# Griffin-style layer with its recurrent pair spread over three slots, transposes moved, and weight loads spread

## The edit

The recurrent pair of slot t now lies over three slots. The branch projection and the convolution stay in slot t. The gate projection, the LRU gates, tanh, silu, decay and its square go to slot t + 1, the multiplier, product and scan to t + 2, and `XC` gets a third buffer. `keep_h` goes from VectorE to ScalarE. The transposes and `ut` of a block come one slot after its scaling, with a second buffer for the scaled block; ScalarE's squares write their unused output to another place. An output block makes its second half first, and only the first half waits for `ut`. The history taps of the convolution are made for two pairs at a time, every second slot. The `rstd` of blocks 16 to 20 goes from GpSimd to ScalarE. The rest of layer 0's input weights come in another order; layer 1's weights are issued in slots 5 to 11 and no longer in 2 to 5, the first residual rows in slots 3 to 6 and no longer in 0 to 3.

```diff
-        XC, A2M, TR, SG, TI = [pair(0), pair(1)], pair(3), [pair(4), pair(2)], [pair(5), pair(6)], pair(7)
+        XC, A2M, TR, SG, TI = [pair(0), pair(1), EXTP[:, :, 31:]], pair(3), [pair(4), pair(2)], [pair(5), pair(6)], pair(7)
...
+        def scaled(b):
+
+            return FN[:, 512:1024].bitcast(BF16) if b % 2 and b < 22 else XS[:, :]
+
+        def junk(b):
+
+            if b < 4:
+                return XS0[b]
+            if b < 22:
+                return FN[:, 0:512].bitcast(BF16)
+            if b == 22:
+                return WK[:, 7695:8207].bitcast(BF16)
+            return A2M[:, 0, :].bitcast(BF16)
+
...
-                src = XS0[b] if b < 4 else XS[:, :]
+                src = XS0[b] if b < 4 else scaled(b)
...
-                    if outs_before(b - 4):
-                        e.wait_ge(dve_res, outs_before(b - 4))
+                    if b > 9:
+                        e.wait_ge(dve_res, b - 9)
...
-                for half in range(2):
+                for half in (1, 0):
+                    if bank is PO and half == 0:
+                        e.wait_ge(dve_ut, min(o + LAG + 5, NB))
...
             for t in range(2 * NP):
                 inproj(t, 0, 0)
                 inproj(t, 1, 0)
-                if t == 0:
-                    transposes(4)
+                if 0 < t <= NP:
+                    lru_gates(t - 1, 0)
+                if t <= NP:
+                    transposes(t + 4)
+                if 0 < t <= NP:
+                    inproj(t - 1, 0, 1)
+                    inproj(t - 1, 1, 1)
+                    lru_gates(t - 1, 1)
                 sample(t)
                 if t >= LAG:
                     out(t - LAG)
-                inproj(t, 0, 1)
-                if t < NP:
-                    lru_gates(t, 0)
-                    inproj(t, 1, 1)
-                    lru_gates(t, 1)
-                else:
+                if t >= NP:
+                    inproj(t, 0, 1)
                     inproj(t, 1, 1)
                     grouped(t)
-                for b in blocks(t)[-1:]:
-                    transposes(b)
+                    for b in blocks(t):
+                        transposes(b)
...
+            def keep_h(t):
+                j = t % 4
+                e.wait_ge(dve_scan, 2 * t + 2)
+                e.activation(out=HSTp[:, 2 * j:2 * j + 2, :], in_=XC[t % 3][:, :, T - 1:T], func=AF.Copy).then_inc(act_hst, 1)
...
+            e.wait_ge(pool_init, 2)
+            e.activation(out=SETC[:, 0:1], in_=NEGH[:, 0:1], func=AF.Exp).then_inc(act_set, 1)
...
             for t in range(2 * NP):
                 if t < NP:
+                    if t > 2:
+                        keep_h(t - 3)
                     if t:
+                        for b in blocks(t):
+                            square(b)
+                            rstd(b)
+                    conv_tap(t, 0)
+                    if t == 0:
+                        e.wait_ge(ld_wi, 16)
+                        e.activation(out=W_i[:].rearrange("p n j -> p (n j)"), in_=XR[3][:, :], func=AF.Copy).then_inc(act_w, 1)
+                    elif t > 1:
+                        multiplier(t - 2)
+                    conv_tap(t, 1)
+                    if t == 0:
+                        for b in blocks(t):
+                            square(b)
+                            rstd(b)
+                        e.wait_ge(dve_der, 6)
+                    else:
+                        tanhs(t - 1, 0)
+                        silu(t - 1)
+                        tanhs(t - 1, 1)
                         decay(t - 1)
-                    conv_tap(t, 0)
-                    for b in blocks(t)[:1]:
-                        square(b)
-                        if b < NP:
-                            rstd(b)
-                    conv_tap(t, 1)
-                    if t:
-                        multiplier(t - 1)
-                    else:
-                        e.wait_ge(dve_der, 6)
-                        square(5)
-                        rstd(5)
-                    tanhs(t, 0)
-                    silu(t)
-                    tanhs(t, 1)
                 else:
                     if t == NP:
+                        keep_h(t - 3)
+                    if t < NP + 2:
+                        multiplier(t - 2)
+                    if t == NP:
+                        keep_h(t - 2)
...
-            def keep_h(t):
-                j = t % 4
-                e.wait_ge(dve_scan, 2 * t + 2)
-                h = XC[t % 2][:, :, T - 1:T]
-                e.tensor_tensor(out=HSTp[:, 2 * j:2 * j + 2, :], in0=h, in1=h, op=ALU.max).then_inc(dve_hst, 1)
...
             for t in range(2 * NP):
+                if 2 <= t < NP + 2:
+                    bterm(t - 2)
+                    scan(t - 2)
+                if t <= NP and t % 4:
+                    ut(t + 4)
+                if t < NP:
+                    conv(t, 0)
+                if 0 < t <= NP and t % 4 == 0:
+                    ut(t + 4)
+                if t < NP:
+                    conv(t, 1)
+                if t == 0:
+                    ut(4)
+                if LAG <= t < NP:
+                    residual(t - LAG)
                 if 0 < t <= NP:
                     vmul(t - 1)
-                if t < NP:
-                    conv(t, 0)
-                    if t == 0:
-                        ut(4)
-                    conv(t, 1)
-                else:
+                if t >= NP:
                     pooled(t, 0)
                     pooled(t, 1)
                     sample(t)
                 if t > NP + LAG + 1:
                     final(t - LAG - 2)
-                if t >= LAG:
+                if t >= NP:
                     residual(t - LAG)
                 if t > NP:
                     gate_z(t - 1)
-                if 0 < t <= NP:
-                    bterm(t - 1)
-                    scan(t - 1)
-                for b in blocks(t)[-1:]:
-                    ut(b)
-                if 0 < t <= NP:
-                    keep_h(t - 1)
+                if t >= NP:
+                    for b in blocks(t):
+                        ut(b)
...
-                cs = slice(2 * j, 2 * j + 2)
+                j, n = t % 4, 5 * (t // 2)
+                cs = slice(2 * j - 2, 2 * j + 2)
...
+                if b == 4:
+                    e.wait_ge(pe_tr, 1)
+                elif b > 22:
+                    e.wait_ge(pe_tr, b)
+                elif b > 5:
+                    e.wait_ge(pe_tr, b - 1)
+                e.tensor_scalar(out=scaled(b), in0=XN[b % 2][:, :], scalar1=SS[:, b % 4:b % 4 + 1], scalar2=0.0,
                                 op0=ALU.mult, op1=ALU.add).then_inc(pool_xs, 1)
...
-            w_in_dma(0, 0, 0)
-            w_in_dma(0, 0, 1)
             e.wait_ge(ld_wr, 16)
             e.tensor_copy(out=W_r[:].rearrange("p n j -> p (n j)"), in_=XR[2][:, :]).then_inc(pool_w, 1)
-            e.wait_ge(ld_wi, 16)
-            e.tensor_copy(out=W_i[:].rearrange("p n j -> p (n j)"), in_=XR[3][:, :]).then_inc(pool_w, 1)
+            w_in_dma(0, 0, 0)
             w_in_dma(0, 1, 0)
-            w_in_dma(0, 1, 1)
             for t in range(2 * NP):
-                if 0 < t <= NP:
+                if t == 0:
+                    cast(t, 0)
+                    w_in_dma(0, 0, 1)
+                    cast(t, 1)
+                    w_in_dma(0, 1, 1)
+                    scale(4)
+                    scale(5)
+                elif t < NP:
+                    scale(t + 5)
+                    if t > 1:
+                        gate_h(t - 2)
+                    cast(t, 0)
                     a_squared(t - 1)
-                if t == 0:
-                    scale(4)
-                    cast(t, 0)
                     cast(t, 1)
-                    scale(5)
-                    history_taps(t)
-                elif t < NP:
-                    cast(t, 0)
-                    if t + 5 < NP:
-                        scale(t + 5)
-                    cast(t, 1)
-                    if t + 5 >= NP:
-                        rstd(t + 5)
-                        scale(t + 5)
-                    if t + 4 < NP:
+                    if t + 4 < NP and t % 2:
                         history_taps(t)
                 else:
+                    if t < NP + 2:
+                        gate_h(t - 2)
                     if t == NP:
+                        a_squared(t - 1)
                         hist_in(t)
...
-                if 0 < t <= NP:
-                    gate_h(t - 1)
...
-                if t == 0:
+                if t == 1:
                     w_out_dma(0, 0)
                     w_out_dma(0, 1)
-                elif t == 2:
-                    w_in_dma(1, 0, 0)
-                    w_in_dma(1, 0, 1)
-                elif t == 3:
-                    w_in_dma(1, 1, 0)
-                    w_in_dma(1, 1, 1)
-                elif t == 4:
+                elif 5 <= t < 9:
+                    w_in_dma(1, (t - 5) // 2, (t - 5) % 2)
+                elif t == 9:
```

(85 more changed lines are left out.)

47 lines of the change are left out of this document (20 added, 27 removed).

## The computation

```python
D_MODEL = 1024; SEQ = 2048; DEPTH = 2          # layer 0: recurrent, layer 1: pooling
def recurrent_layer(x, ...):
    xb, gate = jnp.split(rmsnorm(x, g) @ w_in, 2, axis=-1)
    xc, new_buf = causal_conv(xb, conv_buf, conv_w, conv_b)      # 4 taps
    r  = sigmoid(blockdiag(xc, w_r) + b_r); ig = sigmoid(blockdiag(xc, w_i) + b_i)
    log_a = -8 * r * softplus(-lam); a = exp(log_a)
    h_t = a_t * h_{t-1} + sqrt(1 - a_t**2) * ig_t * xc_t         # a scan over time
    return x + (h * silu(gate)) @ w_out
def pool_layer(x, ...):
    xb, gate = jnp.split(rmsnorm(x, g) @ w_in, 2, axis=-1)
    z = (grouped(causal_mean(xb) - xb, w_grp) + b_grp) * scale
    return x + (z * silu(gate)) @ w_out
# y = rmsnorm(pool_layer(recurrent_layer(x)))
```

## Where the time went without the edit

| | before |
|---|---|
| median of 3 runs | 512.22 us (511.63 to 546.01) |
| profiled execution, its own time | 513.47 us |
| span of the slowest core (core 5) | 511.9 us |
| spans of the eight cores | 506.5 to 511.9 us |
| busy PE, DVE, ACT, POOL | 83%, 77%, 60%, 50% of the span |
| the same from 160 to 180 us (layer 0) | 17.37, 18.72, 17.78, 14.16 of 20 us |

### One profiled run, no edit

The page is one execution under the profiler, slowest core; times in us unless marked ns, Lnnn a source line. Parts: engine busy times, 40 slices in busy tenths (PEclk is TensorE's granted clock), DMA queues, the critical chain, the costliest instruction groups (busy, mean ns, idle before and its releaser), DMA issues.

```text
span 511.9 us, 8332 instructions; the slowest of 8 cores (506.5 to 511.9 us)
## 1 busy us (share of the span) xinstructions
PE 424.9 (83%) x2312; PEld 198.8 (39%) x2312; DVE 395.1 (77%) x501; ACT 306.0 (60%) x442; POOL 257.0 (50%) x315
## 2 busy tenths in 40 slices
PE   2667477898887896878888999979979999999991
PEld 1233133343333343333444455434435455444440
DVE  2737959999999999999979756876875775787565
ACT  5369689989988987886865332324644542443322
POOL 0456758867677758666667502333430641232131
PEclk9978788899999998989989989999989999999996
DMA  7999999978952233321325432722213322322185
GB/s 237 247 180 218 187 208 169 176 153 124 223 185 97 88 126 124 124 92 73 120 87 146 143 124 78 230 100 83 83 43 123 105 83 83 104 83 83 42 277 202
DMA packets 30868, 69.77 MB, mean 136 GB/s; under 512 B 2435, under 2 KB 15747, under 8 KB 30806
## 3 DMA queue, kind: packets, MB, share of 16 engines
q1 hardware_dynamic: 19350, 57.17, 33.6%
q0 software_dynamic: 11472, 12.06, 17.1%
HBM read 63.64 MB, written 18.36 MB: 160 GB/s over the span
## 4 chain that ended last, share of the span: by engine, by line
PE 42%; DVE 21%; issue 13%; DMA 11%; POOL 7%; ACT 5%; DVEq 1%; SPq 1%; POOLq 0%; ACTq 0%
PE PG L303 13%; PE PO L470 10%; PE PA L303 8%; DMA W_in<-a_w_in 7%; DVE WK L733 6%; DMA HG<-a_w_in 3%; PE PR L328 3%; DVE WK L759 3%; DVE ST L766 2%; PE PO L276 2%; DVE WK L797 2%; POOL HG L1083 2%; PE PG L380 2%; DVE WK L723 2%; ACT L552 2%
## 5 line engine op out<-in xcount | busy, mean ns | idle before, releaser
L303 PE MATMUL PG<-UT,W_in 128*128 128x512 bf16 x512 | 127.3, 400 | 13.4 <-DMA W_in<-a_w_in 7.0
L303 PE MATMUL PA<-UT,W_in 128*128 128x512 bf16 x512 | 121.7, 393 | 1.6 <-DVE UT L717 1.6
L470 PE MATMUL PO<-W_out,HG 128*128 128x512 bf16 x464 | 104.9, 379 | 4.3 <-POOL HG L1083 3.9
L543 ACT ACTIVATE WK<-PG 128x1024 f32<-128x1024 f32 x32 | 32.8, 1024 | 96.1 <-PE PG L303 90.6
L303 PEld LDWEIGHTS PG<-UT,W_in 128*128 128x128 bf16 x512 | 51.8, 102 | 82.4 <-issue 29.5
L733 DVE SCALAR_TENSOR_TENSOR WK<-PA,VT,WK 128x511 f32<-128x511 f32 (+2 forms) x96 | 71.7, 747 | 12.6 <-ACT WK L534 5.5
L303 PEld LDWEIGHTS PA<-UT,W_in 128*128 128x128 bf16 x512 | 50.5, 101 | 60.1 <-issue 9.5
L1115 POOL COPY ST<-EXT 128x15 f32<-128x15 f32 x32 | 11.4, 360 | 111.9 <-ACT EXT L574 111.9
L470 PEld LDWEIGHTS PO<-W_out,HG 128*128 128x128 bf16 x464 | 44.4, 98 | 58.4 <-issue 7.9
L717 DVE TENSOR_TENSOR UT<-PO,VT 128x1024 bf16<-128x1024 bf16 x30 | 36.5, 1216 | 37.1 <-PE PO L276 36.9
L759 DVE TENSOR_TENSOR_SCAN WK<-WK,ST 128x512 f32<-128x512 f32 x32 | 43.4, 1398 | 3.6 <-DVE WK L749 3.6
(11 more groups left out here) (174 smaller groups left out, 655.6 us busy)
## 6 DMA issues: line engine op xcount, KB each, us to landing
XR<-x_p SPq DMA_DIRECT2D x34, 512.0 KB, 4.8
XN<-x_p SPq DMA_DIRECT2D x30, 512.0 KB, 4.2
x_p<-XR SPq DMA_DIRECT2D x16, 512.0 KB, 3.0
y_p<-XR SPq DMA_DIRECT2D x16, 512.0 KB, 2.9
W_in<-b_w_in POOLq DMA_DIRECT2D x4, 1024.0 KB, 17.9
W_in<-a_w_in POOLq DMA_DIRECT2D x2, 1024.0 KB, 29.3
W_out<-a_w_out POOLq DMA_DIRECT2D x2, 1024.0 KB, 36.3
W_out<-b_w_out POOLq DMA_DIRECT2D x2, 1024.0 KB, 15.0
```

The lines of the kernel that those rows point to most:

```text
L303: last = e.matmul((PG if half else PA)[:, ci, :], lhsT=W_in[l][:, k, m * 128:(m + 1) * 128], rhs=ut[:, k, :], start=(k == 0), stop=(k == N ...
L470: last = e.matmul(bank[:, half, :], lhsT=hg[:, k, s * 128:(s + 1) * 128], rhs=W_out[l][:, k, half * 512:(half + 1) * 512], start=(k == 0), ...
L543: e.activation(out=SG[t % 2], in_=PG[:, :, :], func=AF.Silu).then_inc(act_sil, 1)
```

## Expected

Layer 0 was taken as bound by VectorE's order of work, layer 1 by TensorE. Slots (6 to 9 us), start (5 to 8) and layer 1 (perhaps 2), against some 4, were summed to 13 us less: 499 us, range 489 to 509.

## On the chip

Run time went up by 4.4%.

| | before | after |
|---|---|---|
| median time | 514.66 us | 537.28 us |
| ratio, with its 95% interval | 1 | 1.0437 (1.0393 to 1.048) |
| spans of the eight cores, profiled execution | 506.5 to 511.9 us | 530.2 to 532.9 us |

The kernel is 4.4% slower; 499 us was forecast, 13 us less than before, and it became 22.6 us more.

The account below looks back on a forecast made before the run.

Parts of the forecast that it names:

- 1.44 us less of VectorE's work would show in each slot: Layer 0, VectorE: moving the keeping of the state off it takes 1.44 us, alone leaving about 13.5 us in slot 12.
- The longer round: Layer 0, tanh through decay, square and multiplier to product: about 28 us per two slots, saving 6 to 9 us over eleven.
- The start: Start of layer 0: TensorE's 7.0 us wait for the gate weights mostly goes, saving 5 to 8 us.
- The passage to layer 1: Beginning of layer 1: a gate projection and two scans still to do, costing some 4 us on TensorE.
- Layer 1, perhaps 2 us less: Layer 1: bound by TensorE, so it gains little, perhaps 2 us.
- The way to the other side: Layer 0: round takes 31 us per two slots through ScalarE's order, giving 522 us; slower by over 2% had chance 0.06.

Follow-up runs that it names:

- the kernel with three edits: Changed kernel with output blocks a slot later, multiplier ahead of the tap, state of pair 14 kept behind pair 15's tanhs: median span 521.4 us, 1.024 of kernel before.
- the start's edit: On top of the kernel with three edits, product and scan of pair 0 put behind the convolution of pair 2 on VectorE: median span 521.35 us, 1.024.

## Afterwards

### Why the prediction was wrong

Times within the kernel are told by the start of the residual addition that each slot has, as the median of the eight cores (of four at a like clock for the kernel with three edits).

**The main cause.** The change lets each pair of layer 0 finish a slot later, while the engines' fixed orders still ask for its result at the same place. Output block `t - 5` needs the fourth pair of its tile in the slot in which that pair is scanned; the multiplier of an old pair stands behind the convolution tap of a new one on ScalarE; the state of pair 14 is kept ahead of the tanhs of pair 15. At layer 1's fourth slot the changed kernel was 24.5 us behind the kernel before. With these three orders mended together (output blocks a slot later, the multiplier ahead of the tap, the state kept behind the tanhs) 16.9 us of that were gone, and the median span of cores at a like clock came from 531.6 to 521.4 us, which is 1.024 of the kernel before. One at a time, the output blocks a slot later gave 1.032, the multiplier ahead of the tap 1.033, the state kept later 1.038; the last alone is not clear of the changed kernel by its time, but the fourth slot of layer 1 came 3.3 us sooner.

**The step that failed first: 1.44 us less of VectorE's work would show in each slot.** The prediction took VectorE's order as the bound of a slot and the keeping of the state, a copy of two values a partition, as work to be saved. VectorE was indeed busy nearly all the time (18.94 of 20 us from 200 to 220 us), but busy time contained waits. The copy ended at 215.86 us, GpSimd's product beside it at 215.83; without a GpSimd instruction beside it the same copy took 0.15 us. With this copy alone moved to ScalarE the kernel before took 0.9988 (0.9966 to 1.001) of its time, and VectorE's next multiplication grew from 1.21 to 2.50 us. The Trainium skill ("SBUF — State Buffer", section "SBUF: two separate sides") says that GpSimd and VectorE share a pair of ports by an exclusive lock held for a whole instruction, which a VectorE instruction with two operands in SBUF needs as well. This trace agrees: the copy, which has two operands in SBUF, took 1.44 us beside GpSimd's product and 0.15 without.

**The longer round, 28 us for two slots, and 0.5 to 0.8 us saved per slot.** The prediction saw that the round through ScalarE, GpSimd and VectorE gets longer, but counted only its length and not where each step stands in its engine's order. From slot 5 to slot 15 the kernel took 249.5 - 103.2 = 146.3 us before and 262.4 - 109.5 = 152.9 after: 0.7 us more per slot, not less. VectorE waited 25.3 us for the multiplier, TensorE 13.6 for the gated product. With the three orders mended a slot took 14.4 us, against 14.7 before (slots 6 to 15): what the longer pipeline itself brings is 0.3 us a slot.

**The start, 5 to 8 us less.** TensorE's wait of 7.0 us for the gate weights did go, but slot 5 came 6.3 us later. The copy that closes the first half of the convolution in slots 0, 1 and 2 began at 24.8, 44.4 and 63.0 us, in the kernel before at 27.3, 44.2 and 57.8. So a gain of 2.5 us is gone in slot 1, where ScalarE waits 10.9 us for the input rows of a block that its new order squares ahead of the tap; no run moved that square, so what it costs isn't shown. In slot 2 VectorE waits 6.0 us for the multiplier of pair 0, with the convolution of pair 2 behind it. With that scan put behind the convolution, slot 3 was late instead and the median span the same (521.4 us both times). Which step of the start would have to be shorter remains open.

**The passage to layer 1, 4 us against.** Mis-sized: it took 24.5 - 12.9 = 11.6 us more. The gate projection of pair 15 does cost 3.62 us, and its two gates more; ScalarE's order and output block 12 add waits of 3.27 and 5.51 us on TensorE, the grouped matmul one of 2.81, and block 12 then ran 6.23 us, at a granted clock of 0.50 up to 298 us, and not 3.6. With the three orders mended the passage took 62.5 us against 60.0 before, 2.5 more: the forecast had the work, and left out the waits.

**Layer 1, perhaps 2 us less.** Right: from 24.5 behind at its fourth slot to 21.8 at the end.

**The sum.** The terms as stated add up to 9 to 15 us less, 12 in the middle; 13 was written. The slip is small beside the miss.

**The way to the other side.** The prediction named a way to 522 us, ScalarE's order in the long round, and gave 0.06 to a kernel slower by over 2%. The mechanism was a part of what happened (the multiplier ahead of the tap brings 1.1%), but the passage and the output blocks were not in it, and the time was 537.28 us.

Left over: with the three orders mended the kernel was 7.7 us behind at slot 6, 5.1 at slot 15 and 7.6 at layer 1's fourth slot. So what is left is the start, whose cause is open, and 2.5 us of the passage.

### What to carry to other kernels

Where engines work through fixed orders, spreading a unit of work over one more stage is a change to every consumer: list who takes each result and in which stage, and move those consumers, or the new slack becomes their wait. Before counting an instruction as work to be saved, compare its time with its size and its end with the ends on the neighbouring engine: 1.44 us for two values a partition was a wait (alone the copy took 0.15), and taking the instruction away only passed the wait on. Price a wait of TensorE with the clock behind it: a block of 16 matmuls took 3.6 us at the full granted clock and 6.23 behind a wait of 5.5 us. What a longer pipeline leaves to do at a change of phase (here a gate projection and two scans) has to be costed with the orders there, not only by its busy time.

### What the runs showed of the hardware that was not expected

A VectorE instruction that is held up by GpSimd shows the hold as its own busy time. In the kernel before, the same copy of two values a partition took 0.15 us without a GpSimd instruction beside it; beside GpSimd's product it took 1.02 to 1.96 us in 101 of 104 cases (eight cores, 80 to 270 us), each time ending within 0.03 us after that product.

In the kernel with the three orders mended some cores ran layer 1 at a lower granted clock, though layer 1's work is the same. Windows of one execution (us, then busy us of PE, PEld, DVE, ACT and POOL with counts, granted clock, DMA share, GB/s); first core 5, then core 1 of the other die:

```profile
290.00:350.00 60.00, 55.43 (x408) 27.84 (x407) 40.38 (x52) 20.21 (x32) 16.39 (x29) 0.97 0.53 154
350.00:420.00 70.00, 65.06 (x339) 31.34 (x338) 48.87 (x55) 33.31 (x53) 25.94 (x46) 0.98 0.25 81
```

```profile
290.00:350.00 60.00, 57.19 (x369) 27.24 (x367) 37.92 (x50) 16.55 (x26) 14.29 (x28) 0.79 0.41 125
350.00:420.00 70.00, 68.02 (x296) 31.15 (x295) 41.52 (x48) 29.80 (x46) 18.49 (x37) 0.81 0.27 91
```

Core 1 was granted 0.79 and 0.81 of 2.4 GHz, core 5 0.97 and 0.98; TensorE had been busy on both for most of the stretch before (76.36 and 75.45 of the 90 us from 200 to 290 us, at 0.94). The Trainium skill ("TensorE: Matmul & The Clock Gate", section "Seeing it yourself") knows a current limit that takes a whole die to 13/16 of the clock, which is 0.81. The trace agrees with that level, but not with the whole die: with the start's edit too, cores 2 and 3 of one execution were granted 0.80 from 350 to 420 us, cores 0 and 1 of the same die 0.98. No run here shows why some cores fall to it and others do not.
